# Even layer's output projection of nine blocks by seven products of quarter blocks, with the weight sums made by GpSimd

**Trace summary.** The page is one execution under the profiler, slowest core; times in us unless marked ns, Lnnn a source line. Parts: engine busy times, 40 slices in busy tenths (PEclk is TensorE's granted clock), DMA queues, the critical chain, the costliest instruction groups (busy, mean ns, idle before and its releaser), DMA issues. The chain is left out here.

```text
span 3606.5 us, 59523 instructions; the slowest of 8 cores (3584.4 to 3606.5 us)
## 1 busy us (share of the span) xinstructions
PE 3461.8 (96%) x18184; PEld 1686.1 (47%) x18184; DVE 2222.9 (62%) x4104; ACT 1404.0 (39%) x2458; POOL 1012.6 (28%) x996
## 2 busy tenths in 40 slices
PE   6999999999999999999999878999999999999996
PEld 3444444444444444444444438744444444444443
DVE  2356456646655755655674646686675868677675
ACT  3233433323433433343342225645363534535352
POOL 1000244522202211211220020233635434363642
PEclk9999999999999999999999988999999999999998
DMA  9895667686766776878786549756657676665754
GB/s 214 157 247 194 233 229 231 230 280 230 236 239 214 242 251 234 260 228 252 235 245 218 189 169 291 252 205 199 240 181 245 207 239 224 205 236 181 246 200 151
DMA packets 231042, 807.90 MB, mean 224 GB/s; under 512 B 19536, under 2 KB 89808, under 8 KB 188240
## 3 DMA queue, kind: packets, MB, share of 16 engines
q1 hardware_dynamic: 169696, 625.98, 52.1%
q0 software_dynamic: 61040, 178.12, 17.1%
HBM read 680.12 MB, written 162.53 MB: 234 GB/s over the span
## 5 line engine op out<-in xcount | busy, mean ns | idle before, releaser
L450 PE MATMUL bk<-s_hT,s_ring 128*128 128x512 bf16 x5760 | 1260.0, 381 | 14.4 <-DMA s_ring<-wb_in 6.2
L450 PEld LDWEIGHTS bk<-s_hT,s_ring 128*128 128x128 bf16 x5760 | 563.0, 98 | 698.7 <-issue 29.6
L478 PE MATMUL bk<-s_ring,s_YG 128*128 128x512 bf16 x1792 | 389.1, 379 | 0.0
L1335 PE MATMUL bk<-s_hA,s_ringb 128*128 128x512 bf16 x1536 | 343.2, 379 | 0.0
L1481 ACT ACTIVATE s_SA<-bk 128x512 f32<-128x512 f32 x320 | 186.5, 597 | 390.5 <-PE bk L1359 182.8
L843 DVE TENSOR_TENSOR s_xr<-bk,s_xr 128x512 f32<-128x512 f32 x128 | 87.2, 690 | 349.2 <-PE bk L478 316.3
L478 PEld LDWEIGHTS bk<-s_ring,s_YG 128*128 128x128 bf16 x1792 | 174.5, 98 | 208.6
L582 ACT ACTIVATE s_YG<-bk 128x512 bf16<-128x512 f32 x256 | 152.8, 597 | 297.1 <-PE bk L450 297.1
L1335 PE MATMUL bk<-s_S,s_ringb 128*128 128x512 bf16 x1152 | 260.4, 379 | 0.9 <-DVE s_SA L1596 0.9
L1789 POOL TENSOR_SCALAR s_VN<-s_VR,s_rstd 128x256 bf16<-128x256 f32 x128 | 136.9, 1084 | 340.0 <-DVE s_rstd L46 340.0
L1335 PEld LDWEIGHTS bk<-s_hA,s_ringb 128*128 128x128 bf16 x1536 | 148.2, 98 | 178.2 <-issue 3.8
(11 more groups left out here) (187 smaller groups left out, 5130.2 us busy)
## 6 DMA issues: line engine op xcount, KB each, us to landing
s_ring<-wb_in SPq DMA_DIRECT2D x168, 1024.0 KB, 7.4
s_ringb<-WU SPq DMA_DIRECT2D x336, 512.0 KB, 4.7
s_ring<-wb_out SPq DMA_DIRECT2D x60, 1024.0 KB, 6.0
s_xr<-x SPq DMA_DIRECT2D x68, 512.0 KB, 8.5
s_ring<-wb_df SPq DMA_DIRECT2D x32, 1024.0 KB, 14.1
X<-s_xr POOLq DMA_DIRECT2D x64, 512.0 KB, 4.3
s_xn<-x SPq DMA_DIRECT2D x14, 2048.0 KB, 14.7
WU<-s_wp POOLq DMA_DIRECT2D x24, 896.0 KB, 5.7
```

What stands on the lines that cost most here:

```text
L450: ins = e.matmul(out=bank(*key)[:], lhsT=sv[:, k, ec * 128:(ec + 1) * 128], rhs=h[:, k, :], start=(k == 0), stop=(k == 7))
L478: ins = e.matmul(out=bank("out", j, m)[:], lhsT=Y[:, ek, r * 128:(r + 1) * 128], rhs=sv[:, ek % 4, hf * 512:(hf + 1) * 512], start=(ek == ...
L1335: ins = e.matmul(out=bank(kind, p, P, q)[:], lhsT=lhsT, rhs=rhs, start=(k == 0 and P in FIRST), stop=(k == 3), skip_group_check=P not in F ...
```

**Old kernel.**

| | us |
|---|---|
| median of three runs | 3891.26 |
| lowest and highest of the three | 3606.76, 4056.06 |
| the profiled execution | 3608.3 |
| its span, slowest core (core 4) | 3606.5 |
| spans of the eight cores | 3584.4 to 3606.5 |

**Reference program.**

```python
def even_layer(x, g, w_in, conv_w, pool_w, pool_scale, w_out):
    h = rmsnorm(x, g)
    p = jnp.einsum('bsd,de->bse', h, w_in)
    a_h, a_b, a_c, a_z, b_v, b_z = jnp.split(p, EVEN_SPLITS, axis=-1)
    y_a = short_conv_mixer(a_h, a_b, a_c, conv_w) * jax.nn.silu(a_z)
    y_b = multiscale_pool_mixer(b_v, pool_w, pool_scale) * jax.nn.silu(b_z)
    y = jnp.concatenate([y_a, y_b], axis=-1)
    return x + jnp.einsum('bse,ed->bsd', y, w_out)
```

**Modification.** For blocks 5 to 13 the product of Y (512 tokens by 2048) and the weights (2048 by 1024) is cut into quarters and made by seven products of 16 matmuls each, 112 in place of 128. VectorE makes the sums of quarters of Y, in `poolw`, in the buffers `hb` and in place. The partial results share four PSUM banks; ScalarE copies P1, P6 and P7 out while the next product accumulates on top, and VectorE adds copies and banks to `xr`. The seven weight operands (1 MB each, where the four chunks of before were 1 MB each) are made by GpSimd in eight further tasks (kind `e`) ahead of the others: three tasks in each of the iterations 2 to 5, then two in each of 6 to 15, where before two were made in each of 3 to 14. The four `cv` tasks are tasks 8 to 11. SyncE now issues the load of `xr` ahead of the last four weight loads of such an iteration, where it came behind all of them.

```diff
+OUT_BY_SEVEN = range(5, 14)
...
+    wu_out0 = dscr("wu_out0", [7, 128, 4096], BF16)
...
+                if k[0] == "so":
+                    for P in STORED:
+                        for q in range(2):
+                            place((turn[0] + q + (0 if P in ("P1", "P6", "P7", "P4") else 2)) % 8, "so", k[1], P, q)
+                    turn[0] += 4
+                    continue
...
-            hb = [sbt(ph, "hb%d" % i, [128, D], BF16) for i in range(4)]
+            hball = sbt(ph, "hb", [128, 4 * D], BF16)
+            hb = [hball[:, r * D:(r + 1) * D] for r in range(4)]
...
+            SUM1, SUM2, SUM4 = (v.rearrange("p (k t) -> p k t", k=8) for v in (poolw[:], hball[:, 0:2048], hball[:, 2048:4096]))
+            SA = [PA, PB]
+            SB = T1
...
+                if i - 1 in OUT_BY_SEVEN:
+                    order.append(("so", i - 1))
+                    loads.extend(("su", i - 1, n, ("so", i - 1, P, 1)) for n, P in enumerate(STORED))
+                elif i <= NU:
...
+            def row_added(j, r):
+                if j in OUT_BY_SEVEN:
+                    return [evd("so", j, "P4", r - 2) if r >= 2 else evd("so", j, "P3", r)]
+                return [evd("out", j, 2 * r), evd("out", j, 2 * r + 1)]
...
+                        elif kind == "su":
+                            e.wait_ge(unit_out, 16 * 8)
+                            s = wu_out0[c]
...
-                        n_in = (12 if i < NU else 0) + 2 + (4 if i <= NU else 0)
-                        for _ in range(n_in):
+                        n_in = (12 if i < NU else 0) + 2 + (7 if i - 1 in OUT_BY_SEVEN else 4 if i <= NU else 0)
+                        for m in range(n_in):
                             load_w(w)
                             w += 1
-                        if i <= NU:
+                            if i - 1 in OUT_BY_SEVEN and m == n_in - 5:
+                                load_xr(i - 1)
...
+                    def out_by_seven(j):
+                        Y = YG[j % 2]
+                        LEFT = {"P1": Y[:, 0:8, 0:256], "P2": Y[:, 8:16, 0:256], "P6": SUM2, "P5": SUM1,
+                                "P7": Y[:, 0:8, 256:512], "P4": Y[:, 8:16, 256:512], "P3": SUM4}
+                        SUMS = {"P5": 1, "P6": 2, "P7": 3, "P3": 4}
+                        for n, P in enumerate(STORED):
+                            if P == "P1":
+                                e.wait_ge(conv_done, 8 * (j + 1))
+                            elif P == "P2":
+                                e.wait_ge(pool_done, 8 * (j + 1))
+                            elif P in SUMS:
+                                e.wait_ge(sum_done, 4 * (j - OUT_BY_SEVEN[0]) + SUMS[P])
+                            e.wait_ge(*slot_in("su", j, n))
+                            u, a = slot("su", j, n)[:].rearrange("p (k d) -> p k d", k=8), LEFT[P]
+                            first = P in ("P1", "P2", "P5")
+                            for q in range(2):
+                                reuse(e, "so", j, P, q)
+                                for kt in range(8):
+                                    ins = e.matmul(out=bank("so", j, P, q)[:], lhsT=a[:, kt, q * 128:(q + 1) * 128], rhs=u[:, kt, :],
+                                                   start=(first and kt == 0), stop=(kt == 7), skip_group_check=not first)
+                                ins.then_inc(*fill("so", j, P, q))
...
+                    def keep(j):
+                        for P, dst in (("P1", SA), ("P6", SB), ("P7", SA)):
+                            for q in range(2):
+                                if P == "P1":
+                                    e.wait_ge(pool_done, 8 * (j + 1))
+                                elif P == "P6":
+                                    e.wait_ge(conv_done, 8 * (j + 1))
+                                else:
+                                    e.wait_ge(*side_of(j, q + 1))
+                                e.wait_ge(*full("so", j, P, q))
+                                e.activation(out=dst[q][:, 0:512], in_=bank("so", j, P, q)[:], func=AF.Copy
+                                             ).then_inc(*drained("so", j, P, q))
...
+                    def sums(j):
+                        Y = YG[j % 2]
+                        A11, A21 = Y[:, 0:8, 0:256], Y[:, 0:8, 256:512]
+                        A12, A22 = Y[:, 8:16, 0:256], Y[:, 8:16, 256:512]
+                        n = 4 * (j - OUT_BY_SEVEN[0])
+                        e.wait_ge(pool_done, 8 * (j + 1))
+                        if j > OUT_BY_SEVEN[0]:
+                            e.wait_ge(*full("so", j - 1, "P5", 1))
+                        else:
+                            e.wait_ge(*full("fb", 9, 7))
+                        e.tensor_tensor(out=SUM1, in0=A21, in1=A22, op=ALU.add).then_inc(sum_done, 1)
+                        e.wait_ge(sum_done, n + 1)
+                        for r in range(4):
+                            e.wait_ge(*full("t", j + 2, r))
+                        e.tensor_tensor(out=SUM2, in0=SUM1, in1=A11, op=ALU.subtract).then_inc(sum_done, 1)
+                        e.tensor_tensor(out=A21, in0=A11, in1=A21, op=ALU.subtract).then_inc(sum_done, 1)
+                        e.wait_ge(sum_done, n + 2)
+                        e.tensor_tensor(out=SUM4, in0=A12, in1=SUM2, op=ALU.subtract).then_inc(sum_done, 1)
+
+                    def residual_by_seven(j):
+                        def side(P, S, r0, hf):
+                            for q in range(2):
+                                if hf == 0 or r0:
+                                    e.wait_ge(xr_in[r0 + q], 16 * (j + 1))
+                                e.wait_ge(*evd("so", j, P, q))
+                                x = xr[r0 + q][:, hf * 512:(hf + 1) * 512]
+                                e.tensor_tensor(out=x, in0=S[q][:, 0:512], in1=x, op=ALU.add).then_inc(side_done, 1)
+
+                        def direct(P, r0, hf):
+                            for q in range(2):
+                                e.wait_ge(*full("so", j, P, q))
+                                x = xr[r0 + q][:, hf * 512:(hf + 1) * 512]
+                                if P != "P4":
+                                    e.wait_ge(*side_of(j, {"P2": 1, "P3": 3, "P5": 5}[P] + q))
+                                e.tensor_tensor(out=x, in0=bank("so", j, P, q)[:], in1=x, op=ALU.add).then_inc(*drained("so", j, P, q))
+
+                        side("P1", SA, 0, 0)
+                        direct("P2", 0, 0)
+                        side("P6", SB, 0, 1)
+                        side("P7", SA, 2, 1)
+                        direct("P5", 2, 1)
+                        direct("P4", 2, 0)
+                        direct("P3", 0, 1)
...
-                    TASKS = [(kind, kt) for kind in KINDS for kt in range(4)] + [("o", kt) for kt in range(8)]
+                    TASKS = [("e", kt) for kt in range(8)] + [(kind, kt) for kind in KINDS for kt in range(4)] + [("o", kt) for kt in range(8)]
...
+                        elif kind == "e":
+                            dst = wu_out0[:, :, kt * 512:(kt + 1) * 512]
...
-                        casting = 3 <= i < 15
+                        tasks = range(3 * (i - 2), 3 * (i - 1)) if i < 6 else range(2 * i, 2 * i + 2) if i < 16 else ()
                         for r in range(4):
                             e.wait_ge(*evd("t1", j, r))
                         e.dma_start(out=HT[j], in_=HF[:, 0:4096]).then_inc(ht_out, 16)
-                        if casting:
-                            unit_load((i - 3) * 2)
+                        if tasks:
+                            unit_load(tasks[0])
                         if 11 <= i < 15:
                             cast_mc((i - 11) * 2)
                             ncast += 1
                         if i == NU:
                             store_x1(i - 1)
                         store_f(j)
-                        if casting:
-                            for n in range(2):
-                                if n:
-                                    unit_load((i - 3) * 2 + n)
-                                unit_make((i - 3) * 2 + n)
+                        for n in tasks:
+                            if n > tasks[0]:
+                                unit_load(n)
+                            unit_make(n)
```

More of the change, by code:

```diff
@@ L236, in build @@
             chain0 = sem("l0_chain")
+            sum_done = sem("l0_sum_done")
+            side_done = sem("l0_side_done")
             PART1 = (("ah", 0), ("ac", 4))
@@ L309, in slot_in, with out_read, side_of @@
                 return (ring_loaded[b], 16 * len([v for v in range(b, w + 1, NRING) if v >= NW0]))
+            def out_read(j):
+                if j in OUT_BY_SEVEN:
+                    return full("so", j, "P3", 1)
+                return full("out", j, 7)
+            def row_added(j, r):
+                if j in OUT_BY_SEVEN:
+                    return [evd("so", j, "P4", r - 2) if r >= 2 else evd("so", j, "P3", r)]
```

(44 more changed lines are left out.)

**Forecast.** TensorE was taken to bound the kernel where the change acts: 3606.8 us less 31.1 us of matmuls, plus 3 us for slips and 12 us for one GpSimd stall, gives 3591 us, range 3570 to 3622 us.

**Effect.** New time over old: 1.0049, so close to no change.

| | before | after |
|---|---|---|
| median of seven runs each, us | 3606.76 | 3631.67 |
| lowest, us | 3600.12 | 3617.82 |
| slowest core of the profiled execution | 3606.5 (core 4) | 3630.1 (core 2) |
| spans of the cores, us | 3584.4 to 3606.5 | 3595.6 to 3630.1 |

Ratio after to before 1.0049, 95% interval 1.0035 to 1.0063: about 18 us slower, where 16 us faster was forecast. The medians of this table, and the median of 3891.26 us ahead of the prediction, include runs that were disturbed; ratios here compare undisturbed runs alone.

The account below looks back on a forecast made before the run.

Parts of the forecast that it names:

- The gain of the products: TensorE's output projection in nine blocks: 16 matmuls of 0.216 us fewer save 3.45 us a block, 31.1 us in all.
- The work beside TensorE: VectorE's four sums at 1.2 to 1.7 us each fit; normalisation has 2.4 us slack; ScalarE's six copies fall into idle time.
- The place and time of the stall: First block by seven products: GpSimd's store of residual rows comes 113 us into it, products start at 101 us.
- The size of the stall: First block by seven products: one stall of some 12 to 30 us, once, or none; 12 us taken.
- its worst case: Strongest way to slower: the GpSimd stall reaches 30 us; slower by over 2% was given 0.05.
- 63 us a task: GpSimd's centred tasks in iteration 5: at the pace of the faster of two earlier ones, there is no stall.
- The ring of weight buffers "still ahead": Weight loads in blocks by seven products: traffic grows by 3 MB a block, with the ring still ahead.
- 3 us for slips: Allowance for small slips, 3 us added to the forecast time.
- The way to slower that the prediction named: Weight loads and residual reload starve products 10 us every block, GpSimd stall 30 us: 3696 us; over 2% slower 0.05.

**Why the prediction was wrong.**

**Main cause.** The changed kernel ends 0.49% later because GpSimd stores the residual rows of block 4 too late. Three weight tasks with centring, 222 us of work, lie in an iteration of 128 us (iteration 5); the store of the rows stands behind them, at 887.5 us; the load that refills the rows waits for it at the head of SyncE's queue, ahead of four weight loads of the first block by seven products (block 5). On the slowest core, core 2, TensorE waits 34.7 us, then 9.2 us, and that iteration takes 173.4 us where those without a wait take 124.4 us. With the store alone moved ahead of the third task, the same kernel was faster than the kernel before, ratio 0.9967 (0.9954 to 0.9980), against 1.0049 (1.0035 to 1.0063).

**The gain of the products: right.** The prediction took 16 matmuls of 0.216 us off each of nine blocks, 31.1 us. An iteration without a wait went from 127.9 to 124.4 us, 3.5 us each, 31.5 us in nine.

**The work beside TensorE: right.** The four sums that VectorE makes for a block were estimated at 1.2 to 1.7 us each and said to fit; all four took 1.22 or 1.23 us. VectorE on core 2, block 6 of the changed kernel:

```profile
1044.73 1.22 DVE L935 TENSOR_TENSOR s_poolw<-s_YG 128x2048 bf16<-128x2048 bf16 x1
1046.32 1.23 DVE L939 TENSOR_TENSOR s_hb<-s_poolw,s_YG 128x2048 bf16<-128x2048 bf16 x1 [0.38 <-DVE s_poolw L935]
...
1076.60 4.87 DVE L805 SCALAR_TENSOR_TENSOR s_hb<-s_xr,s_rs,s_g1r 128x1024 bf16<-128x1024 f32 x4 [0.18 <-DVE s_rs L46]
```

The sum that the third product reads is ready at 1047.6 us, and that product starts at 1052.5 us. The norm ends at 1081.5 us, and its transposes run at 1083.6 us without a wait: 2.1 us of slack, where 2.4 us were read before the change.

**The place and time of the stall: right.** The store was to be issued 113 us into the first block by seven products. It was issued 115.6 us into it (887.53 - 771.97) on core 2, and the products started at 100.5 us, forecast 101.

**The size of the stall: the step that failed.** The prediction put one stall of 12 us into its sum, a value between no stall and 12 to 30 us, and 30 us was its worst case too. It was 49.0 us on the slowest core and 40.6 to 50.2 us on the eight. On core 2 the iteration is 49.0 us longer than one without a wait: 34.67 us for the weights of the fourth product (P5), 9.17 us for the next input weights, 2.9 us because the 63 matmuls after that ran at a mean granted clock of 0.81 instead of 1.00, and some 2 us in P5 itself, whose first matmuls ran at a mean granted clock of 0.60. The error has three parts. It gave some weight to 63 us a task, at which there is no stall; three tasks took 222 us, 74 us each. It took the wait to be the lateness of the store, 113 less 101 us, and left out the way from there: the store's own landing (SyncE could go on at 893 us), the rows (the first two tiles at 904 and 907 us, so that P5's PSUM banks were free at 908.5 us), and then the weights issued behind them, which landed at 917 us with 2 MB of rows ahead of them. With the rows of that block loaded behind its weights the iteration was 157.9 us on that core, so 33.5 us belong to the rows and 15.5 us to the order (12 to 19 us on the eight cores). And it took the stall to end with P5, while everything held back in the queue then came at once: the DMA engines were 99% busy from 917 to 959 us.

The Trainium skill, Trainium Kernel Development and Optimization, section Key Constraints, says that transfers issued from SyncE, ScalarE and GpSimd all run on the same 16 DMA engines and interleave. The trace agrees: GpSimd's stores and SyncE's loads together keep the core's DMA engines at 0.99 here, and when, with the store moved early, the casts of the odd layer's table MC were moved into this crowded stretch as well, a wait of 4.32 us behind block 5 became 10.88 us.

**The ring of weight buffers "still ahead", with 3 us for slips: mis-sized.** Behind blocks 11 and 12 TensorE waited 4.59 and 3.80 us for the next input weights on core 2, and with slow matmuls behind each wait those two iterations took 132.1 and 130.1 us, 13.4 us over 124.4 us. On the eight cores this was between nothing and 13.4 us. With the store moved early and GpSimd's casts of the MC table, which lie in those iterations, moved away, the waits there were at most 1.2 us. So the 3 MB more of a block cost no wait on core 2 where the DMA share was 0.83 (from block 6's products to block 7's), and did where the casts came on top and the share was 0.99.

**The balance.** On core 2: 31.5 us saved, 49.0 us lost in block 5, 13.4 us behind blocks 11 and 12, together 30.9 us slower; the nine iterations grew from 1150.3 to 1180.0 us, 29.7 us. On the other cores they grew by 9 to 25 us; the ratio compares the slowest core of several executions and gives 18 us. The way to slower that the prediction named, ten us of starved products in every block, didn't happen: six of the nine iterations on that core have no wait for weights.

**What fell.** That GpSimd's further tasks slow the other engines: with all tasks and none of the products changed the kernel was 0.8% slower (1.0058 to 1.0102), but mainly through one wait of 24.9 to 28.6 us on each core, at the same store. And that one centring task less in iteration 5 is enough: with the tasks spread so that no iteration has over two, the wait of block 5 went, but waits of 1 to 10 us for the operands of the products and of 7 to 10 us for the input weights came in block 6, partly behind a store that was late again, and the ratio was 0.9991 (0.9965 to 1.0018).

**Open.** In all kernels with the early store TensorE waits 3 to 8 us for input weights behind block 6. On core 2, with the store alone moved, no store holds a load back there (SyncE doesn't stand still), and the DMA engines are full (0.99 to 1.02 for 60 us) with two of GpSimd's tasks in the same stretch; in the changed kernel these two tasks are over 25 us before the products of block 6, the DMA engines are at 0.60 to 0.86, and TensorE doesn't wait. This points to the load of the queues, but no run isolated it. No kernel here realised all of the 31 us; the best ratio, 0.9967, is 12 us.

**What to carry to other kernels.**

Before work is added to an engine that is "28% busy", list what stands behind that work in its program order, and who waits for it: here a store, through it a load, through that load every weight in the same queue. Keep such a store ahead of optional work, and don't put a load that may have to wait for another engine ahead of loads that feed the bottleneck engine. The second alone wasn't enough here: with the rows behind the weights of their block the iteration went from 173.4 to 157.9 us, with the store early to 131.8 us. A stall priced by the lateness of its cause alone is too cheap: add each landing down to the operand that TensorE needs, what is queued before it, and the backlog and slower clock after it; here a store that came 15 us behind the start of the products (12 us were forecast) cost 49 us.

**What the runs showed of the hardware.**

A short wait of TensorE costs more than its length. Behind the 4.59 us wait of block 11, core 2, the next 63 matmuls of the changed kernel took 16.91 us, where 63 take 13.98 us without a wait. Behind the 3.80 us wait of block 12 they took 15.66 us; behind a wait of 1.05 us, in the kernel with the store moved early, 63 took 13.97 us. The granted clock says why:

```profile
1696.00:1714.00 18.00, 17.19 (x72) 7.47 (x74) 8.66 (x18) 6.89 (x12) 0.00 (x0) 0.81 0.99 369
```

This window of core 2 is the one behind the first of these waits; the mean granted clock is 0.81 of full speed, where an iteration without a wait has 1.00. It is made of the two levels: 0.50 (1.2 GHz) from 1696.5 to 1700 us, 0.54 in the next 3 us, and 1.00 (2.4 GHz) from 1703 us on. The iterations with the two waits were longer by 7.7 us for 4.59 us and by 5.7 us for 3.80 us.
